# The context's output projection and post-norm moved into the latent attention

### What does this kernel compute?

```python
def reference(...):
    xp, xs = x_prompt, x_sample                 # 32 x 256 context tokens, 8 x 1024 latent tokens, D = 1024
    for l in range(2):
        sh1, sc1, g1, sh2, sc2, g2 = modulation(cond, w_ada[l], b_ada[l])      # for context and for latent
        hp, hs = modulate(xp, sh1_p, sc1_p), modulate(xs, sh1_s, sc1_s)
        if l == 0:
            op, kp, vp = even_mixer(hp, w_in_a, ..., w_out_a, None)            # context: its own tokens
            os_, _, _ = even_mixer(hs, w_in_a, ..., w_out_a, (cache_k, cache_v))
        else:
            op, os_ = conv_mixer(hp, ...), conv_mixer(hs, ...)
        xp = post_norm_residual(xp, op, g1_p, ln_g[l, 0], ln_b[l, 0])
        xs = post_norm_residual(xs, os_, g1_s, ln_g[l, 0], ln_b[l, 0])
        xp = post_norm_residual(xp, conv_ffn(modulate(xp, sh2_p, sc2_p), ...), g2_p, ln_g[l, 1], ln_b[l, 1])
        xs = post_norm_residual(xs, conv_ffn(modulate(xs, sh2_s, sc2_s), ...), g2_s, ln_g[l, 1], ln_b[l, 1])

def even_mixer(h, w_in, q_g, k_g, w_out, ctx_kv):
    f, q, k, v = split(h @ w_in)                # Fourier channels, 8 query heads, 2 key and value heads of 64
    q, k = rms_norm_head(q, q_g), rms_norm_head(k, k_g)
    attn = block_attention(q, k, v)             # latent: axial rope, and 512 cached keys and values more
    return concatenate([fourier_mix(f), attn]) @ w_out, k, v

def post_norm_residual(x, out, gate, g, b):
    return layer_norm(ALPHA * x + gate * out, g, b)
```

### What does the change do?

The context's output projection is no longer a stage between the two attentions. Its 128 matmuls (g counts them: 16 for each of 8 chunks, 8 for each half of 512 tokens) are issued in TensorE's queue among the units of the latent attention: two a unit in units 1 to 11, then one or two a unit, and six ahead of and six behind the transposes at the starts of the jobs of units 12, 24, 36 and 48. They fill banks 6 and 7, one for each half of the tokens, so the value sums stay in banks 4/5 (only job 6 takes 6/7). VectorE adds the residual half by half, ScalarE squares a chunk after an exponential, GpSimd adds the squares; the statistics, the root and the normalisation follow unit by unit once the last matmul is out. The last scaling of the normalised chunks moves into the context's ConvFFN. The 16 groups of layer 1's modulation are spread singly over the units listed in `ADA1_AT`. The context's attention computes what it did, in functions of its own.

```diff
+UNITS = 96
+ADA1_AT = {6: 0, 14: 1, 22: 2, 30: 3, 38: 4, 46: 5, 52: 6, 56: 7, 60: 8, 62: 9, 64: 10, 68: 11, 72: 12, 74: 13, 78: 14,
+           85: 15}
+def output_steps():
+    first, second = {0: 0}, {0: 0}
+    for u in range(1, UNITS):
+        if u % 12 == 0 and u < 49:
+            first[u], second[u] = 6, 6
+        else:
+            first[u], second[u] = 0, 2 if u < 12 or u % 2 else 1
+    span, g = {}, 0
+    for u in range(UNITS):
+        a = min(128, g + first[u])
+        b = min(128, a + second[u])
+        span[u] = (g, a, b)
+        g = b
+    done = {(g // 16, g % 16 // 8): u for u in range(UNITS) for g in range(span[u][0], span[u][2]) if g % 8 == 7}
+    return span, done
+OUT_SPAN, OUT_DONE = output_steps()
+OUT_END = OUT_DONE[7, 1]
...
+        if (l, h, which) == (0, 0, "mix"):
+            return bank(6), bank(7)
         return pair(2), pair(3)
+    def value_bank(jb):
+        return 6 if jb == 6 else 4
...
-            for u in range(units):
-                jb, first = u // npair, u % npair == 0
-                if first and h == 0:
-                    claim([4 + jb % 4], ("attn", h, jb))
-                elif first:
-                    b = 4 + 2 * (jb % 2)
-                    claim([b, b + 1], ("attn", h, jb))
-                    ada_mms(1, 2 * jb, bank(b)[:, 300:306], True)
-                    ada_mms(1, 2 * jb + 1, bank(b)[:, 306:312], False)
-                if u + 2 < units:
-                    scores(u + 2)
-                values(u)
-                if h == 0 and jb > 0:
-                    turn_back(jb - 1)
-                if h == 1 and jb > 0 and u % npair == 3:
-                    turn_back(jb - 1)
-            turn_back(len(jobs) - 1)
...
+        def values_sample(u):
+            j, q0, nq, ktiles = jobs_of(1)[u // 12]
+            kt, b = ktiles[u % 12], value_bank(u // 12)
+            pe.wait_ge("p", 1, u)
+            if kt < 8:
+                pe.wait_ge("v", 1, kt)
+                pe.wait_ge("vones", 1)
+            else:
+                pe.wait_ge("cv")
+            for a in range(2):
+                for t in range(4):
+                    ins = mm(bank(b + a)[:, 65 * t:65 * t + 65], pT[u % 4][:, a * 512 + t * 128:a * 512 + (t + 1) * 128],
+                             va[1][:, kt, j // 2, 0:65], start=u % 12 == 0 and t == 0, stop=u % 12 == 11,
+                             skip_group_check=True)
+            ins.then_inc(*C.inc("pe_done", "o", 1, u))
...
+        def output_part(g0, g1):
+            for g in range(g0, g1):
+                d, t, kc = g // 16, g % 16 // 8, g % 8
+                if kc == 0:
+                    claim([6 + t], ("z" if t else "zh", 0, 0, "mix", 0, d))
+                name = ("wo", 0, 0, d // 2)
+                w, w0 = wslot(*name), 1024 * (d % 2)
+                pe.wait_ge("w", *name)
+                if kc < 4:
+                    pe.wait_ge("fo", 0, kc, 0)
+                    pe.wait_ge("fo", 0, kc, 1)
+                else:
+                    pe.wait_ge("attn", 0, 4 * (kc - 4) + 3)
+                ins = mm(bank(6 + t), w[:, w0 + 128 * kc:w0 + 128 * kc + 128], hh[0][:, kc, 512 * t:512 * t + 512],
+                         start=kc == 0, stop=kc == 7)
+                if kc == 7:
+                    ins.then_inc(*C.inc("pe_done", *(("pr", 0, 0, "mix", 0, d) if t else ("prh", d))))
+        def stats_half(t):
+            claim([6, 7], ("varh", t))
+            pe.wait_ge("cbf")
+            pe.wait_ge("zab", 0, 0, "mix", 0)
+            mm(bank(6), onesD, zab[:, 512 * t:512 * t + 512], start=True, stop=True)
+            pe.wait_ge("sab", 0, 0, "mix", 0)
+            ins = mm(bank(7), onesD, sab[:, 512 * t:512 * t + 512], start=True, stop=True)
+            ins.then_inc(*C.inc("pe_done", *(("st", 0, 0, "mix", 0) if t else ("sth",))))
+        def attention_sample():
+            scores(1, 0, 0)
+            scores(1, 1, 1)
+            for u in range(UNITS):
+                if u + 2 < UNITS:
+                    scores(1, u + 2, u % 2)
+                g0, g1, g2 = OUT_SPAN[u]
+                if u % 12 == 0:
+                    jb = u // 12
+                    output_part(g0, g1)
+                    if 0 < jb < 6:
+                        turn_back(1, jb - 1)
+                    output_part(g1, g2)
+                    claim([value_bank(jb), value_bank(jb) + 1], ("attn", 1, jb))
+                    raw = 0
+                    values_sample(u)
+                else:
+                    values_sample(u)
+                    output_part(g0, g2)
+                if u in ADA1_AT:
+                    ada_mms(1, ADA1_AT[u], bank(value_bank(u // 12))[:, 300 + 6 * raw:306 + 6 * raw], False)
+                    raw += 1
+                if u >= 72 and u % 12 == 3:
+                    turn_back(1, u // 12 - 1)
+                if u in (OUT_END + 5, OUT_END + 8):
+                    stats_half(0 if u == OUT_END + 5 else 1)
+            turn_back(1, 7)
 
...
-        attention(0)
-        project(0, 0, "mix", 8, 1)
-        attention(1)
+        attention_prompt()
+        attention_sample()
...
+        def root_first(u):
+            K = NORMS[0]
+            for t in range(2):
+                rs = rstd_sb[:, 512 * t:512 * t + 512]
+                if u == OUT_END + (10 if t else 7):
+                    act.wait_ge("G", 1, 7)
+                    act.wait_ge(*(("st",) + K if t else ("sth",)))
+                    activate(rs, bank(6), AF.Square).then_inc(*C.inc("act_done", "m2h", t))
+            if u == OUT_END + 12:
+                act.wait_ge("varh", 1)
+                act.wait_ge("eps")
+                activate(rstd_sb, rstd_sb, AF.Ln, bias=epsln[:, 0:1]).then_inc(*C.inc("act_done", "lnvar", *K))
+                act.wait_ge("lnvar", *K)
+                activate(rstd_sb, rstd_sb, AF.Exp, scale=-0.5).then_inc(*C.inc("act_done", "rstd", *K))
...
-        def attention_sample(norm):
-            for u in range(96):
+        def attention_sample():
+            for u in range(UNITS):
                 exponential(1, u)
-                if u in (0, 2):
-                    step(norm)
+                for d in range(8):
+                    if u == OUT_DONE[d, 1] + 2:
+                        cast(0, 0, "mix", 0, d)
+                root_first(u)
...
+        def output_half(d, t):
+            dve.wait_ge("dv", 0)
+            dve.wait_ge(*(("pr", 0, 0, "mix", 0, d) if t else ("prh", d)))
+            xs = xs_[0][:, d, 512 * t:512 * t + 512]
+            stt(xs, bank(6 + t), dvs(0, 0, G1, d), xs).then_inc(
+                *C.inc("dve_done", "z" if t else "zh", 0, 0, "mix", 0, d))
+        def output_sum(d):
+            if d == 1:
+                dve.wait_ge("rt", 1, 7)
+            dve.wait_ge("z", 0, 0, "mix", 0, d)
+            if d > 1:
+                dve.wait_ge("zacc", 0, 0, "mix", 0, d - 1)
+            tt(zacc, xs_[0][:, 0, :] if d == 1 else zacc, xs_[0][:, d, :], ALU.add).then_inc(
+                *C.inc("dve_done", "zacc", 0, 0, "mix", 0, d))
+        def variance_half(t):
+            rs, nm = rstd_sb[:, 512 * t:512 * t + 512], nmr_sb[:, 512 * t:512 * t + 512]
+            dve.wait_ge("m2h", t)
+            ts(nm, bank(6), -1.0, None, ALU.mult, ALU.bypass)
+            stt(rs, rs, -1.0, bank(7)).then_inc(*C.inc("dve_done", "varh", t))
+        def normalise_first(d):
+            K = NORMS[0]
+            xs = xs_[0][:, d, :]
+            if d == 0:
+                dve.wait_ge("rstd", *K)
+                dve.wait_ge("varh", 1)
+                tt(nmr_sb, nmr_sb, rstd_sb, ALU.mult).then_inc(*C.inc("dve_done", "nmr", *K))
+                dve.wait_ge("nmr", *K)
+                dve.wait_ge("dv", 0)
+            tt(xs, xs, rstd_sb, ALU.mult).then_inc(*C.inc("dve_done", "xr", *K, d))
+            dve.wait_ge("xr", *K, d)
+            tt(xs, xs, nmr_sb, ALU.add).then_inc(*C.inc("dve_done", "n", *K, d))
+            dve.wait_ge("n", *K, d)
+            ts(hh[0][:, d, :], xs, dvs(0, 0, LGA, d), dvs(0, 0, LBA, d), ALU.mult, ALU.add).then_inc(
+                *C.inc("dve_done", "h", *K, d))
+        def scale_first():
+            for d in range(8):
+                xs = xs_[0][:, d, :]
+                dve.wait_ge("h", *NORMS[0], d)
+                ts(xs, xs, vslice("lng", d, 1), vslice("lnb", d, 1), ALU.mult, ALU.add).then_inc(
+                    *C.inc("dve_done", "y", *NORMS[0], d))
+                yield
+        def attention_sample():
+            for u in range(UNITS):
+                if u % 12 == 0 and 0 < u < 72:
+                    put_back(1, u // 12 - 1)
+                if u >= 72 and u % 12 == 4:
+                    put_back(1, u // 12 - 1)
+                for d in range(8):
+                    if u == OUT_DONE[d, 0] + 1:
+                        output_half(d, 0)
+                    if u == OUT_DONE[d, 1] + 1:
+                        output_half(d, 1)
+                        if 1 <= d <= 6:
+                            output_sum(d)
+                if u == OUT_END + 3:
```

(132 more changed lines are left out.)

### What did one profiled run look like?

How to read it: one execution, slowest core, us unless ns; L and a number is a source line. 1 busy time by engine, 2 the same in 40 slices (tenths; PEclk the granted TensorE clock), 3 DMA queues, 4 the chain that set the end, 5 groups by cost and what they waited for, 6 DMA issues and landing times.

```text
span 1566.1 us, 21791 instructions; the slowest of 8 cores (1562.2 to 1566.1 us)
## 1 busy us (share of the span) xinstructions
PE 1428.8 (91%) x8144; PEld 672.9 (43%) x8144; DVE 1045.7 (67%) x1068; ACT 654.3 (42%) x723; POOL 482.9 (31%) x379
## 2 busy tenths in 40 slices
PE   0478897889999999999999999999999999999994
PEld 0235543554444444444444444444444444444441
DVE  0136874545777777999723776877999525999547
ACT  0234455995444332555411432333555413444323
POOL 1023713001434623344422004004344322444431
PEclk9989997999999999999999999999999999999997
DMA  9974635757444543444544425424444533555692
GB/s 186 223 162 93 103 53 101 122 102 176 72 77 81 90 79 60 69 82 71 103 76 81 75 41 101 71 47 74 71 81 73 105 65 55 107 117 117 107 172 106
DMA packets 39767, 150.77 MB, mean 96 GB/s; under 512 B 5360, under 2 KB 7920, under 8 KB 39408
## 3 DMA queue, kind: packets, MB, share of 16 engines
q0 software_dynamic: 29584, 124.14, 46.9%
q1 hardware_dynamic: 10080, 25.24, 5.1%
HBM read 264.05 MB, written 9.44 MB: 175 GB/s over the span
## 4 chain that ended last, share of the span: by engine, by line
PE 71%; DVE 12%; ACT 7%; issue 4%; DMA 3%; SPq 2%; DVEq 0%; ACTq 0%
PE psall L344 71%; DVE convr L926 4%; ACT x L688 3%; ACT convr L688 3%; DMA x<-xT 3%; SPq L1449 2%; DVE x L926 2%; DVE convr L929 2%; DVE actr L926 1%; DVE convr L1035 1%; ACT rstd L688 1%; DVE x L929 1%; DVE rstd L929 0%; DVE convr L935 0%; DVE rstd L932 0%
## 5 line engine op out<-in xcount | busy, mean ns | idle before, releaser
L344 PE MATMUL psall<-h,slot 128*128 128x512 bf16 x3840 | 833.4, 379 | 5.0 <-DVE convr L926 3.1
L344 PEld LDWEIGHTS psall<-h,slot 128*128 128x128 bf16 x3840 | 375.4, 98 | 460.5 <-issue 10.7
L929 DVE SCALAR_TENSOR_TENSOR convr<-psall,vec,convr 128x1023 f32<-128x1023 f32 (+1 forms) x352 | 447.6, 1280 | 76.9 <-ACT convr L688 57.8
L344 PE MATMUL psall<-actr,slot 128*128 128x512 bf16 x1664 | 360.8, 379 | 3.7 <-DVE actr L926 3.7
L688 ACT ACTIVATE convr<-psall,vec 128x1024 f32<-128x1024 f32 x176 | 196.2, 1115 | 300.2 <-POOL actr L1352 175.4
L344 PEld LDWEIGHTS psall<-actr,slot 128*128 128x128 bf16 x1664 | 162.7, 98 | 200.5 <-issue 4.7
L1352 POOL TENSOR_TENSOR actr<-convr 128x1024 bf16<-128x1024 f32 x88 | 208.5, 2369 | 9.0 <-ACT convr L688 5.4
L929 DVE SCALAR_TENSOR_TENSOR x<-psall,dv,x 128x1024 f32<-128x1024 f32 (+1 forms) x72 | 83.7, 1164 | 182.8 <-PE psall L344 182.8
L688 ACT ACTIVATE convr<-x 128x1024 f32<-128x1024 f32 (+1 forms) x72 | 69.2, 963 | 290.5 <-DVE x L929 274.7
L1343 POOL DMA_DIRECT2D slot<-w_up x88 | 50.9, 578 | 391.7 <-PE psall L344 371.2
L926 DVE TENSOR_TENSOR x<-x,rstd 128x1024 f32<-128x1024 f32 (+1 forms) x144 | 168.2, 1174 | 3.8
(11 more groups left out here) (76 smaller groups left out, 660.1 us busy)
## 6 DMA issues: line engine op xcount, KB each, us to landing
slot<-w_up POOLq DMA_DIRECT2D x88, 512.0 KB, 5.2
slot<-w_down POOLq DMA_DIRECT2D x40, 704.0 KB, 6.6
slot<-w_ada POOLq DMA_DIRECT2D x32, 768.0 KB, 9.4
x<-xT SPq DMA_DIRECT2D x24, 512.0 KB, 29.1
slot<-w_conv POOLq DMA_DIRECT2D x16, 768.0 KB, 6.7
slot<-w_out POOLq DMA_DIRECT2D x16, 512.0 KB, 5.1
yT<-x SPq DMA_DIRECT2D x8, 512.0 KB, 2.6
yT<-x SPq DMA_DIRECT2D x16, 256.0 KB, 2.1
```

What stands on the lines that cost most here:

```text
L344: return pe.e.matmul(*a, **k)
L929: return dve.e.scalar_tensor_tensor(out=out, in0=in0, scalar=scalar, in1=in1, op0=op0, op1=op1)
```

### How long did it take before?

| | before |
|---|---|
| time, median of 3 (lowest to highest) | 1570.94 us (1569.78 to 1571.28) |
| the profiled execution's own time | 1567.67 us |
| span of its slowest core | 1566.1 us |
| TensorE busy | 1428.8 us (91%) |
| VectorE busy | 1045.7 us (67%) |
| ScalarE busy | 654.3 us (42%) |
| GpSimd busy | 482.9 us (31%) |
| mean granted TensorE clock, slowest core | 0.975 |

### What did the forecast say?

In the 146 us stretch, TensorE was taken to bound the first 28 us, ScalarE the latent attention. Changed: 73 + 4 us, then 42 + 5 + 2, and 2 at the end, 128 us; 18 us less gives 1553 us, between 1546 and 1562.

### Faster or slower?

Faster: a run takes 0.73% less time than it did.

The changed kernel took 1559.43 us (median of 4, 1558.69 to 1559.79) against 1570.94 us; the ratio is 0.9927 with a 95% interval of 0.9915 to 0.994, so 11.5 us less (0.73%).

A forecast was written before the change was run, and what follows sets the result against it.

The forecast's parts named there:

- units 0 to 54 become TensorE's, 73 us of its work and 4 us of waits for the squares: Latent attention's first 54 units: 40 us of unit matmuls, 28 of projection, 5 of modulation make 73; squares' waits add 4.
- units 54 to 95 stay ScalarE's, with the roots, a stop and the end 51 us: Latent attention's later units: 42 us, some 5 of statistics and roots, 2 at unit 60's job start, 2 at the end.
- a square waits half a microsecond and is hidden in TensorE's time: Among the latent exponentials: each of eight squares waits for VectorE's sum, holding the next exponential, half a microsecond each, 4 us.
- the seam goes: Between projection and latent attention: the statistics stop (TensorE busy 2.0 of 4 us) and half clock (four exponentials 8 us) vanish.
- the single pair of value banks could make every job start a stop: Latent attention, slower case: job starts and squares stop some 2 us each, 32 us total, kernel 1577 us; slower given 0.05.
- the scaling that moved has room in the ConvFFN: Context's ConvFFN: VectorE's scaling that moves there has room; no size given.

### Why was the prediction right, and where its sum was off?

The main cause of the measured outcome: TensorE stands idle for less time. Between the context's last exponential and its ConvFFN the mean of the 8 cores took 146.0 us before and 136.6 us changed; TensorE's idle time in it fell from 26.1 to 18.1 us, its busy time only from 119.9 to 118.5 us. Waits for exponentials, into which the projection's matmuls went, are 5.2 us of that (16.4 to 11.2 us) and the stop at the norm's statistics, which is gone, 3.8 us; new waits for VectorE took about 1 us back. The clock gave nothing on the whole: TensorE was at half clock for 24.3 us of the first 54 units before and 4.7 us changed, but for 7.3 and 29.4 us of the units behind them.

That the laying of the matmuls among the units brings it, one run shows: with all 128 in one block ahead of the units, and the rest of the change kept, the kernel took 1.0065 of the time before, some 22 us more than the changed one, with 8.1 us more idle time and 28.5 us more at half clock. The forecast of 1553 us, 18 us less, had the direction and the mechanism; 11.5 us were measured.

- Step "units 0 to 54 become TensorE's, 73 us of its work and 4 us of waits for the squares": 79 us measured on the slowest core, TensorE busy 71.3 us of them at a granted clock of 0.98 and idle 7.7 us. The sum held to 2 us, its work put a little too high (the ten matmuls of a unit and two of the projection take 1.10 us from start to start, not 0.74 + 0.44) and its waits too low. Moving the squares to VectorE shortened these units by 4.3 us, and TensorE was then busy 69.3 of their 72.8 us by the mean core: they are TensorE's. Leaving out 96 of the projection's matmuls, 20.9 us of work, shortened them by only 5.0 us (77.4 to 72.4), since 7.9 us more idle time and 18.7 us more at half clock came with it.

- Step "units 54 to 95 stay ScalarE's, with the roots, a stop and the end 51 us": this is the term that was sized wrong. It took 57 us on the slowest core (298 to 355 us). The unit time of 1.00 us and TensorE's 0.74 us were read at full clock. In the changed kernel TensorE, with no projection left, fell to half clock at 300 to 309 us and was there for 20 to 34 us of these units. On core 0, in 34 us at half clock, it was busy 30.9 us while ScalarE was busy 27.5: there TensorE, not ScalarE, was the fuller engine. The nine modulation groups that the change lays into these units (six before) add to its work; the sum counted only the seven of the first part. Adding matmuls that nobody reads raised the clock from 0.70 to 0.87 between 300 and 340 us on core 4 and shortened units 54 to 95 from 53.9 to 51.4 us, although TensorE had more to do. So the clock is a part of the miss, some 2.5 us, and not all of it; the whole kernel's ratio, 0.9913 against 0.9927, is not clear of noise. This fits what the Trainium skill says in "TensorE: Matmul & The Clock Gate", section "What's actually happening": the throttled state is the default and activity releases it. The trace agrees with that in the run with the added matmuls; on core 0 of the changed kernel it does not, where TensorE had no idle gap between 321.8 and 338.0 us and was at half clock all that time.

- Step "a square waits half a microsecond and is hidden in TensorE's time": too small, and it ended too early. Before, ScalarE squared while TensorE projected, and TensorE was idle for only 2.6 of the 31.9 us between the context's last exponential and the first latent one (mean of the 8 cores). Among the exponentials ScalarE waited 8.6 us for the eight squares' inputs, where 4 us had been forecast, and every square holds the next exponential back; the last one stopped TensorE for 1.67 us, on core 0 just before the clock fell. With the squares on VectorE the kernel took 0.9884 of the time before, 6.8 us less than the changed kernel; by the median core units 0 to 54 and units 54 to 95 became 4.3 us shorter each. That is about what the forecast missed by, 6.4 us, and by the mean core the stretch from the context's last exponential to the ConvFFN then took the forecast's 128 us. This gain and that of the added matmuls overlap, since both keep the clock up, and must not be added.

- Step "the seam goes", the stop and the half clock behind the norm's statistics between the projection and the latent attention: true by the trace (scores follow the context's attention at once, the 3.8 us stop is gone, and the 10 to 17 us at half clock behind it have become 0 to 7). It does not carry the gain alone: with the projection in a block and its statistics deferred the kernel was 0.65% slower than before. That kernel has the single pair of value banks too, so what the seam alone is worth no run shows.

- Step "the single pair of value banks could make every job start a stop" (the way to the other side): it is real. In the block version TensorE waited 2.64 us for normalised values and 0.68 us for the copy back at one job start, and 12 units took 14.1 to 16.7 us where they had taken 12.6 to 13.7. In the changed kernel the projection's matmuls fill these stops: TensorE has no such wait in the first 54 units. It does not need the twelve at the borders for that: spread evenly, 2 or 3 a unit, the kernel took 0.9944 of the time before against 0.9927, with intervals that overlap. The squares cost about half of the 2 us each that this way put on them.

- Step "the scaling that moved has room in the ConvFFN": TensorE is busy 335.4 of the first 336 us there, as before.

Left open: what the single pair of banks costs by itself, apart from the half clock that comes with its stops; how the gain divides between the seam and the filled waits; and why the clock stays low as long as it does.

### What carries over to other kernels?

Work that moves into another engine's idle time takes its helpers along: count what the followers (here the squares) put into the queue of the engine that sets the pace, and give them to the engine with room. A stage that leaves TensorE with little to do may have to be priced at half clock, with its unit time taken from rows at that level, not from the best rows. When a buffer is given up to make space, look for the stop it causes and for work that can stand in it; that the work was spread among the units mattered here (0.9927 against 1.0065 in one block), which units it stood in did not (0.9927 against 0.9944, intervals overlapping).

### What did the runs show of the hardware that was not expected?

On core 0 of the changed kernel the granted clock was 1.00 for 75 us in which TensorE was busy 66.4 us, fell behind an idle time of 1.67 us, and was 0.50 for the next 34 us in which TensorE was busy 30.9 us. In the kernel with only a quarter of the projection's matmuls, TensorE was busy 57.2 of 73 us up to unit 54 and the clock averaged 0.79; in the changed kernel it was busy 71.3 of 79 us at 0.98. Less work for TensorE gave a slower TensorE; and with matmuls that nobody reads added, TensorE was at half clock for 10.7 us of units 54 to 95 instead of 29.4 (mean of the 8 cores), and these units became 2.5 us shorter.
